# A new step plan for the work between gathered rows, x loaded into the score buffer, and seventeen rows a tile summed by GpSimd

## What was changed

The plan of steps is set anew: a head of attention takes 8 steps instead of 9, two projection matmuls run per step instead of one, the first quarter of the routing runs two per step, and the top-16 work, 45 steps before, takes all steps from 71 to 124 (54) in tiles 2 to 7. The next tile's x is loaded into e1, free after the last combine, instead of into x1n. The rows summed aside are 17 instead of 14, and GpSimd sums them in two operations each, five steps behind its gathers.

```diff
@@ -79,8 +79,8 @@
 QPICKS = 2 * TOPK
 
 
-SIDE = range(2, 44, 3)
-SIDE_LAG = 2
+SIDE = range(2, 52, 3)
+SIDE_LAG = 5
 
 
 def aside(t, k):
@@ -108,28 +108,45 @@
 class Plan:
 
 
-    def __init__(self, head0=1, headw=9, scores=(0, 1, 4, 5), scale=(3, 8), exp=(4, 9), combine=(11, 12),
-                 flip=(13, 14, 15), evac=(14, 15, 15), values=(15, 16, 17, 18), tops=45):
+    def __init__(self, head0=1, headw=8, scores=(0, 1, 4, 5), scale=(5, 9), exp=(5, 9), combine=(11, 12),
+                 flip=(11, 13, 13), evac=(13, 15, 15), values=(15, 16, 17, 18), tops=None):
         self.head0, self.headw, self.scores, self.scale, self.exp = head0, headw, scores, scale, exp
         self.combine, self.flip, self.evac, self.values = combine, flip, evac, values
-        self.exp_last = (9, 9)
-        self.residual, self.x1n_free = 46, 50
-        self.att = head0 + (HEADS - 1) * headw + values[-1] + 1
-        self.squares, self.norm, self.flip_att = self.att + 1, self.att + 3, self.att + 4
-        self.project = self.flip_att + 1
-        self.x1 = self.project + 2 * DC
-        self.flip_x1 = (self.x1 + 1, self.x1 + 2)
-        self.r2 = self.x1 + 2
-        self.route = self.x1 + 3
-        self.take = tuple(self.route + q * DC for q in range(1, 5))
-        self.top, self.tops = self.take[0] + 1, tops
-        self.gate = self.top + tops
+        self.att = head0 + (HEADS - 1) * headw + values[-1] + 2
+        self.squares, self.norm = self.att + 2, self.att + 4
+        self.flip_att = self.norm
+        self.evac_att = self.flip_att + 2
+        self.project = self.flip_att + 2
+        self.residual = self.project + DC
+        self.x1 = self.project + DC + 3
+        self.flip_x1 = (self.x1 - 1, self.x1 + 1)
+        self.evac_x1 = (self.x1 + 1, self.x1 + 3)
+        self.power, self.r2 = self.x1 + 2, self.x1 + 5
+        self.route = self.x1 + 2
+        last = [self.route + DC // 2 - 1 + DC * q for q in range(4)]
+        self.take = tuple(a + 2 for a in last)
+        self.top = self.take[0] + 2
+        self.tops = PICKS - 3 - self.top if tops is None else tops
+        self.gate = self.top + self.tops
 
         self.sample0, self.samplew = 0, 20
         self.sample_out = self.sample0 + self.samplew * SEQS // GRP
 
     def head(self, k, at, h):
         return [i for i, a in enumerate(at) if k == self.head0 + self.headw * h + a]
+
+    def projects(self, k):
+
+        u = 2 * (k - self.project)
+        return (u, u + 1) if 0 <= u < 2 * DC else ()
+
+    def routes(self, k):
+
+        u = 2 * (k - self.route)
+        if 0 <= u < DC:
+            return u, u + 1
+        u = DC + k - self.route - DC // 2
+        return (u,) if DC <= u < 4 * DC else ()
 
     def choice(self, k):
 
@@ -140,14 +157,14 @@
     first = Plan(head0=0, headw=4, scores=(0, 0, 0, 0), scale=(0, 0), exp=(0, 0), combine=(2, 2), flip=(2, 2, 2),
                  evac=(2, 2, 2), values=(3, 3, 3, 3), tops=40)
     second = Plan(head0=33, headw=4, scores=(0, 0, 2, 2), scale=(1, 3), exp=(2, 3), combine=(4, 4), flip=(5, 5, 5),
-                  evac=(5, 5, 5), values=(6, 6, 6, 6), tops=40)
-    last = Plan(scores=(0, 1, 4, 6))
+                  evac=(5, 5, 5), values=(6, 6, 6, 6))
+    last = Plan(headw=10, scores=(0, 1, 4, 7), scale=(5, 10), exp=(11, 11), combine=(13, 14), flip=(13, 15, 17),
+                evac=(15, 17, 19), values=(18, 19, 20, 21))
     return first if t == 0 else second if t == 1 else last if t == LAST else Plan()
 
 
 PLAN = [plan_of(t) for t in range(TILES)]
-PLAN[0].residual, PLAN[0].x1n_free = 16, 24
-PLAN[LAST].residual = 16
+RESIDUAL = [16] + [PLAN[t + 1].residual for t in range(1, LAST)] + [16]
 
 
 class Counter:
@@ -265,7 +282,7 @@
         sam_kv = [low[3][:, 0:PAGES * 512], low[3][:, PAGES * 512:], low[2][:, PAGES * 512:]]
         sam_q = low[2][:, 0:512].rearrange("p (h n) -> p h n", h=HEADS)
         sam_o = sam[:, 0:ATT]
-        add_o = e1[:, ATT:2 * ATT]
+        add_o = qpw[:, 0:ATT]
 
         def col(i, n=1):
             return sm[:, i:i + n]
@@ -343,7 +360,7 @@
         lam_ready, lam_done = sem("lam_ready"), sem("lam_done")
 
         a_over = sem("a_over")
-        x1n_free = sem("x1n_free")
+        x_free = sem("x_free")
         mask_in = sem("mask_in")
         qp_in = sem("qp_in")
         x1_in = sem("x1_in")
@@ -471,8 +488,8 @@
                 sp.dma_start(qpw[:, :], qp_dram[t]).then_inc(qp_in, 16)
 
             def x_load(t):
-                sp.wait_ge(x1n_free, n(x1n_free))
-                sp.dma_start(x1n, x[t]).then_inc(x1_in, 16)
+                sp.wait_ge(x_free, n(x_free))
+                sp.dma_start(e1, x[t]).then_inc(x1_in, 16)
 
             def sample_load():
 
@@ -501,7 +518,7 @@
                 sp.sem_inc(y_stored, 1)
 
             a_load(0)
-            x_load(0)
+            sp.dma_start(x1n, x[0]).then_inc(x1_in, 16)
 
             sp.wait_ge(folded_lo, n(folded_lo))
             sample_load()
@@ -566,9 +583,23 @@
                                         bass.IndirectOffsetOnAxis(ap=idx[t % 2][:, k:k + 1], axis=0)
                                         ).then_inc(row_landed[s], 16)
 
+            def add_row(t, k):
+
+                s = (t * PICKS + k) % SN
+                pool.wait_ge(amp_ready, n(amp_ready))
+                pool.tensor_scalar(v_ring[s], v_ring[s], amp[:, s:s + 1], None, ALU.mult).then_inc(pool_own, 1)
+                pool.wait_ge(pool_own, n(pool_own))
+                pool.tensor_tensor(x1n, x1n, v_ring[s], ALU.add).then_inc(pool_own, 1)
+                pool.wait_ge(pool_own, n(pool_own))
+                pool.sem_inc(row_free[s], 1)
+                if k == SIDE[-1]:
+                    pool.sem_inc(sum_ready, 1)
+
             for t in range(TILES):
                 for k in range(PICKS if t < LAST else PICKS // 2):
                     gather(t, k)
+                    if aside(t, k - SIDE_LAG):
+                        add_row(t, k - SIDE_LAG)
 
 
         @block.tensor
@@ -790,8 +821,10 @@
 
                 q, c = divmod(u, DC)
                 if u == 0:
-                    pe.wait_ge(t_evac, n(t_evac, 2))
+                    pe.wait_ge(t_evac, n(t_evac))
                     pe.wait_ge(s_free, n(s_free))
+                if u == DC // 2:
+                    pe.wait_ge(t_evac, n(t_evac))
                 if c == 0 and q >= 2:
                     pe.wait_ge(route_free, n(route_free))
                 mm = pe.matmul(route_bank[q % 2], aT[:, c * P:(c + 1) * P], w_route[:, c, q * 512:(q + 1) * 512],
@@ -825,13 +858,13 @@
                             sample_flip()
                 if k == at.flip_att:
                     flip_att()
-                if at.project <= k < at.project + 2 * DC:
-                    project(k - at.project)
+                for u in at.projects(k):
+                    project(u)
                 for m in range(2):
                     if k == at.flip_x1[m]:
                         flip_x1(m)
-                if at.route <= k < at.route + 4 * DC:
-                    route(k - at.route)
+                for u in at.routes(k):
+                    route(u)
 
             def g_step(t, k, w, steps):
                 use, s = divmod(t * PICKS + k, SN)
@@ -846,7 +879,7 @@
                                        v_ring[s][:, m * 512:(m + 1) * 512],
                                        start=(k == 0), stop=(k == steps - 1), skip_group_check=True)
                     mm.then_inc(row_free[s] if k < steps - 1 else y_ready, 1)
-                if k == PLAN[t].residual:
+                if k == RESIDUAL[t]:
                     if 0 < t < LAST:
                         pe.wait_ge(sum_ready, n(sum_ready))
                     for m in range(2):
@@ -943,7 +976,7 @@
             def a_part(k, t):
                 at = PLAN[t]
                 for h in range(HEADS):
-                    for turn in at.head(k, at.exp if t < LAST else at.exp_last, h):
+                    for turn in at.head(k, at.exp, h):
                         exps(1 - turn, t)
                     for m in at.head(k, at.evac, h):
                         if h == 0 and m == 0:
@@ -976,18 +1009,18 @@
                     act.wait_ge(act_own, n(act_own))
                     act.sem_inc(o_free, 1)
                     act.sem_inc(att_raw, 1)
-                if k == at.squares + 1:
+                if k == at.squares:
                     act.wait_ge(ss4_ready, n(ss4_ready))
                     act.activation(rs4, ss4, ACT.Sqrt, scale=1.0 / P, bias=eps).then_inc(rs4_ready, 1)
-                if k == at.flip_att + 1:
+                if k == at.evac_att:
                     evac(aT[:, 0:512], T[:, :])
-                if k == at.flip_x1[0]:
+                if k == at.power:
                     act.wait_ge(x1_sq, n(x1_sq))
                     act.activation(e0, x1n, ACT.Square, accum_out=ss2).then_inc(act_own, 1)
                     act.wait_ge(act_own, n(act_own))
```

(32 more changed lines are left out.)

## The computation

```python
x = x + jnp.concatenate([att, pool_y], axis=-1) @ w_out
xb = rmsnorm(x, norm2_g)
q = (xb @ w_query).reshape(T, 8, 2, 128)
s = einsum('thcd,hcnd->thcn', q, sub_keys)
sv, si = top_k(s, 16)                      # per head and half
cand = sv[:, :, 0, :, None] + sv[:, :, 1, None, :]
top, sel = top_k(cand.reshape(T, 8, 256), 16)
eidx = ...                                 # 128 expert numbers per token
gate = softmax(top)
a = gelu(einsum('td,thkd->thk', xb, w_u[eidx])) * gate
y = x + einsum('thk,thkd->td', a, w_v[eidx])
```

## Baseline

| | us |
|---|---|
| median of three runs (lowest, highest) | 3434.79 (3431.59, 3435.69) |
| the profiled execution's own time | 3440.95 |
| its span in the trace | 3438.2 |
| TensorE busy (matmuls) | 2874.8, 84% |
| VectorE busy | 2301.5, 67% |
| ScalarE busy | 1375.1, 40% |
| GpSimd busy | 1083.7, 32% |
| gathered rows (q0) | 1140.92 MB in 1088 gathers |
| mean granted TensorE clock | 0.944 |

### Its profile

The page is one execution under the profiler, slowest core; times in us unless marked ns, Lnnn a source line. Parts: engine busy times, 40 slices in busy tenths (PEclk is TensorE's granted clock), DMA queues, the critical chain, the costliest instruction groups (busy, mean ns, idle before and its releaser), DMA issues.

```text
span 3438.2 us, 28993 instructions
## 1 busy us (share of the span) xinstructions
PE 2874.8 (84%) x7210; PEld 1251.3 (36%) x7210; DVE 2301.5 (67%) x5180; ACT 1375.1 (40%) x3794; POOL 1083.7 (32%) x1107
## 2 busy tenths in 40 slices
PE   7999787798789878977997799779977897789877
PEld 3445742343234323423442344234423442334321
DVE  2232367459767975797579757975797579766954
ACT  1221124533543354335433544354435443443333
POOL 0000012233333343334333333333333333333342
PEclk9999899999899989998999899989998999999999
DMA  5214449799999999999999999999999999999998
GB/s 206 89 67 159 142 194 374 287 381 365 407 421 408 383 411 421 394 381 411 414 392 382 405 420 385 388 387 414 394 388 371 410 402 379 376 391 392 369 417 371
DMA packets 185773, 1215.97 MB, mean 354 GB/s; under 512 B 22233, under 2 KB 22617, under 8 KB 46217
## 3 DMA queue, kind: packets, MB, share of 16 engines
q0 software_dynamic: 156672, 1140.92, 82.9%
q1 hardware_dynamic: 27904, 69.11, 5.7%
q10 hardware_dynamic: 1040, 4.19, 0.3%
HBM read 1200.28 MB, written 14.04 MB: 353 GB/s over the span
## 4 chain that ended last, share of the span: by engine, by line
DVE 39%; PE 35%; DMA 12%; ACT 9%; issue 5%; POOL 0%; DVEq 0%; SPq 0%; ACTq 0%; PEldq 0%; POOLq 0%
PE Y L845 16%; DVE big L1458 10%; DMA big<-in_wuv,idx 6%; DVE slot L1458 5%; DVE qpw L1303 5%; PE S L775 4%; PE Y L595 3%; DVE qpw L1300 3%; PE S L595 3%; DVE sam L1458 2%; DMA qpw<-qp_dram 2%; DVE work L1309 2%; DMA slot<-in_wuv,idx 2%; PE S L797 2%; ACT L1013 2%
## 5 line engine op out<-in xcount | busy, mean ns | idle before, releaser
L845 PE MATMUL Y<-big,diag 128*128 128x512 f32 (+1 forms) x2264 | 1146.0, 633 | 268.1 <-ACT diag L1034 261.5
L565 POOL DMA_INDIRECT big<-in_wuv,idx x622 | 607.0, 976 | 1278.1 <-PE Y L845 905.0
L1458 DVE CUSTOM_DVE_ANT_0 big<-S,big 128x1024 f32<-128x1024 f32 x622 | 757.3, 1224 | 270.3 <-DMA big<-in_wuv,idx 239.5
L1013 ACT ACTIVATE gel<-dots 128x1 f32<-128x1 f32 x1088 | 219.0, 201 | 1408.1 <-DVE dots L1458 1389.9
L845 PEld LDWEIGHTS Y<-big,diag 128*128 128x128 f32 (+1 forms) x2264 | 416.3, 195 | 902.8 <-issue 892.5
L845 PE MATMUL Y<-slot,diag 128*128 128x512 f32 (+1 forms) x1132 | 576.1, 633 | 142.1 <-ACT diag L1034 138.5
L565 POOL DMA_INDIRECT slot<-in_wuv,idx x311 | 304.0, 977 | 540.7 <-PE Y L845 454.4
L1458 DVE CUSTOM_DVE_ANT_0 slot<-S,slot 128x1024 f32<-128x1024 f32 x311 | 380.6, 1224 | 138.9 <-DMA slot<-in_wuv,idx 125.3
L1034 ACT ACTIVATE diag<-ident,amp 128x128 f32<-128x128 f32 x926 | 371.8, 401 | 30.3
L845 PEld LDWEIGHTS Y<-slot,diag 128*128 128x128 f32 (+1 forms) x1132 | 206.3, 194 | 457.1 <-issue 449.3
L845 PE MATMUL Y<-sam,diag 128*128 128x512 f32 (+1 forms) x564 | 287.0, 634 | 68.7 <-ACT diag L1034 67.2
(11 more groups left out here) (189 smaller groups left out, 2358.7 us busy)
## 6 DMA issues: line engine op xcount, KB each, us to landing
big<-in_wuv,idx POOLq DMA_INDIRECT x622, 8.7
big<-in_w_in SPq DMA_DIRECT2D x8, 1024.0 KB, 11.3
big<-in_wqT SPq DMA_DIRECT2D x4, 2048.0 KB, 7.9
slot<-in_wuv,idx POOLq DMA_INDIRECT x311, 8.7
big<-in_xT SPq DMA_DIRECT2D x9, 512.0 KB, 3.7
big<-in_x SPq DMA_DIRECT2D x9, 512.0 KB, 4.5
big<-in_mt SPq DMA_DIRECT2D x9, 512.0 KB, 5.1
qp_dram<-big SPq DMA_DIRECT2D x9, 512.0 KB
```

Source lines behind the costliest of these rows:

```text
L565: pool.indirect_dma_start(ring[s], None, wuv, bass.IndirectOffsetOnAxis(ap=idx[t % 2][:, k:k + 1], axis=0)).then_inc(row_landed[s], 16)
L845: mm = pe.matmul(Y[0:w, m * 512:(m + 1) * 512], diag[:, d * P:d * P + w], v_ring[s][:, m * 512:(m + 1) * 512], start=(k == 0), stop=(k == ...
L1013: act.activation(gel[:, s:s + 1], dots[:, s:s + 1], ACT.Gelu).then_inc(act_own, 1)
L1458: dot = dve.tensor_tensor_reduce(out=u_ring[s], in0=H[:, :], in1=u_ring[s], scale=1.0, scalar=0.0, op0=ALU.mult, op1=ALU.add, accum_out=do ...
```

## Forecast, written ahead of the run

Bounds differ by stage, with a DMA floor of 2.50 us a row. Gains of 10 us (top-16) and 3 us (attention) a tile make 91 us in seven tiles; less about a quarter, 67 us: 3368 us, range 3305 to 3436.

## On the chip

New time over old: 1.0372, so slower.

| | us |
|---|---|
| before, median of four runs (lowest, highest) | 3435.24 (3431.59, 3437.71) |
| after, median of four runs (lowest, highest) | 3562.43 (3560.72, 3564.99) |
| ratio after / before, 95% interval | 1.0372 (1.0354, 1.039) |

The account below looks back on a forecast made before the run.

Parts of the forecast that it names:

- The step that failed: Attention steps: three gathers of 1.02 us, GpSimd's two operations and issue gaps need some 6.9 of 7.5 us per three steps.
- The add: GpSimd's two-input operation in each sum of the attention steps, priced at 1.90 us.
- The one-input operation: GpSimd's multiplication in each sum of the attention steps, put at about 1 us, an estimate from half the inputs.
- The other side: GpSimd, held up by VectorE, needs 8.7 us per three steps, costing 13 us a tile, near 3460; slower: chance 0.15.
- Spreading the top-16 work over 54 steps instead of 45: Top-16 steps: VectorE just meets the DMA; 54 steps take 138 us instead of 148, 10 us less a tile.
- 21 for the attention steps: Attention: VectorE loses 14 sums of 1.28 us; 41 steps go from 2.65 to 2.57 us, 3 us a tile.
- steps with four matmuls: Doubled projection and routing steps: four matmuls take 3.3 us; with GpSimd's queue, about a quarter off the 91 us gain.
- GpSimd's fuller queue: GpSimd's added work counts against the gain; with the four-matmul steps, about a quarter off 91 us, leaving 67.

## Review

### Why the prediction was wrong

The prediction was 3368 us, faster, with a top of the range at 3436; the kernel takes 3562.43.

**The main cause.** GpSimd, which issues the gathers in program order, became full in the attention steps. A sum takes it 2.86 us for the multiplication and 2.35 for the add; with three gathers and the fixed gaps it needs 9.64 us for three steps in which the DMA at 420 GB/s would need 7.5. The DMA moved some 328 GB/s there instead of 395. Between the traces before and after, the first 64 steps of tiles 1 to 7, in which the sums stand, grew by 211 us; the other 64 shrank by 71, and tile 0 by 20. With the sums alone put back on VectorE, in one operation of 1.28 us, and all else of the change kept, the kernel took 3355.47 us: the engine of the sums costs 207 us. Put alone into the kernel before, GpSimd's sums made it 3608.55 us, 176 more.

**The step that failed** is the claim that three gathers, a sum and the gaps take GpSimd 6.9 of the 7.5 us of three steps. The gathers were about right (1.02 us counted, 0.94 the median). The add was taken from a row of a GpSimd multiplication of the same size, 1.90 us, in which one operand was broadcast; the add of two full tensors took 2.35 (which of these differences makes it longer was not tested). The one-input operation was put at about 1 us, "from half the inputs", and took 2.86: the number of inputs did not price it. The pair was 5.2 us instead of 2.9. For the gaps the prediction left 0.9 us; they came to 1.55, of which 0.81 stood behind the add. With 2.3 us more in the sum alone, 6.9 would have been 9.2, above 7.5, and the forecast would have turned. With the operation cut to 256 of its 1,024 columns, and order and waits as they were, the kernel took 3397.67 us in its one run: the length of the operations is what counts.

**The other side was named, and priced too low.** The prediction's way to a slower kernel was just this, GpSimd as the pace, with 8.7 us for three steps, 13 us a tile and an end near 3460. Measured, it is 9.64 us, or 3.21 a step; against 2.65 over 51 steps that is 0.56 x 51 = 29 us a tile, 201 in seven. VectorE did not stretch the two operations, as the prediction had supposed on this side: the medians, 2.86 and 2.35 us, are nearly their minima, 2.84 and 2.34. They are that long without it. With one of the two operations priced without any row, and a margin of 0.6 us in 7.5, a chance of 0.15 for slower was too little.

**The rest held in the main, in part by luck.** Spreading the top-16 work over 54 steps instead of 45 was to bring VectorE down to the pace of the DMA; the rate there went from 380 to 421 GB/s. For that the prediction counted a gain of 70 us in seven tiles; with VectorE's sums steps 64 to 127 of tiles 1 to 7 took 65 us less. The rest of the forecast 67 us was 21 for the attention steps, for the sums that VectorE loses, less 24 for steps with four matmuls and for GpSimd's fuller queue. With VectorE's sums the first 64 steps took as long as before, so neither term was measured by itself; what shows of the four matmuls is that the rate falls to 392 and 371 GB/s where TensorE is full with them. Tile 0, which the prediction did not count, gave 17 us. That the whole came to 77 us is therefore near 67 partly by luck. So is the sum with the right price, 3435 - 67 + 201 = 3569, 7 us from the measurement: it still holds the gain of 21 us in the attention steps, which GpSimd's pace rules out, and leaves out tile 0.

**What is open.** With nine sums a tile instead of seventeen, GpSimd was not full any more, and the kernel took 3404.25 us, 49 above the one with VectorE's sums. Whether the eight rows that go back to TensorE or what a single sum still holds up makes these 49 us was not told apart; 25.3 us of GpSimd's time went into waiting for the scale of a sum before it could begin.

### What to carry to other kernels

An engine that issues the transfers on which everything waits has little time to give, even when it is busy only a third of the span: count its whole period in the stage in question, with gaps, against the period of what bounds that stage. An operation that has no row on an engine is not priced from its number of inputs; without a row, give the range the whole span of plausible prices, above all when the sum ends within a tenth of the limit. And look at the stage in which the moved work stands: VectorE was busy 23.18 of 24 us in the top-16 steps, but the sums stood in the attention steps, where it was busy 18.50. Taking them off VectorE could not shorten the top-16 steps; the last 64 steps of a tile, which hold these, took 167.4 us with VectorE's sums and 166.5 without.

### What the runs showed of the hardware

GpSimd's one-input multiplication by a number per partition (2.86 us for 128x1024 f32) is longer than its two-input add of the same size (2.35). At 256 columns it took 0.94 us, which comes to (2.861 - 0.944) / 768 = 2.5 ns a column and about 0.3 us besides, an estimate from two sizes. The Trainium skill, GPSIMD Engine Reference, section 3.1 (Elementwise — side-by-side cycle accounting), gives 4497 ns for an add of 2048 columns; half of it, an estimate of 2.25 us, agrees with the 2.35 here. Its section 4.1 (Engine selection) calls one-input operations roughly line-rate; for this one the trace does not agree, and 2.86 us decides.

One of VectorE's operations with two SBUF tensors as inputs, the combine of two attention parts, took longer while GpSimd computed. The combine of 128x640, line 1219 before and 1251 after, from the groups by shape over 1560 to 1656 us of the kernel before, and over 1584 to 1752 of the kernel after:

```profile
L1219 DVE SCALAR_TENSOR_TENSOR work<-work,sm 128x640 f32<-128x640 f32 x4 | 3.5, 886 | 0.6
```

```profile
L1251 DVE SCALAR_TENSOR_TENSOR work<-work,sm 128x640 f32<-128x640 f32 x4 | 5.7, 1428 | 0.0
...
L1494 DVE CUSTOM_DVE_ANT_0 big<-S,big 128x1024 f32<-128x1024 f32 x30 | 36.7, 1225 | 49.6 <-DMA big<-in_wuv,idx 49.4 <-DVE work L1251 0.2
```

The mean goes from 0.89 to 1.43 us, and with VectorE's sums on the new plan it was 0.88; the dot product, which reads one operand from PSUM, stays at 1.22. The four combines behind the mean of 1.43, in order of time:

```profile
1609.43 2.22 DVE L1251 SCALAR_TENSOR_TENSOR work<-work,sm 128x640 f32<-128x640 f32 x1
1636.21 0.88 DVE L1251 SCALAR_TENSOR_TENSOR work<-work,sm 128x640 f32<-128x640 f32 x1
...
1662.90 1.70 DVE L1251 SCALAR_TENSOR_TENSOR work<-work,sm 128x640 f32<-128x640 f32 x1
...
1687.04 0.90 DVE L1251 SCALAR_TENSOR_TENSOR work<-work,sm 128x640 f32<-128x640 f32 x1
```

The two of 0.88 and 0.90 us met none of GpSimd's arithmetic. The one of 1.70 began while GpSimd's add was running; the one of 2.22 began 0.41 us before a multiplication of 2.87. The Trainium skill, SBUF — State Buffer, section "SBUF: two separate sides", says that a VectorE operation with two SBUF inputs and a GpSimd operation that reads SBUF lock one another out of a shared port pair, and that the one that starts first has it for its whole instruction. The trace agrees that they hold one another up; the combine of 2.22 us does not fit the second part, since it started first and was still 1.33 us longer. VectorE was busy only some 13 of 24 us in this stretch; what the longer combines cost the kernel was not measured.
